# Seven-product units of a SwiGLU layer: sums of products kept in PSUM, partial sums copied out by ScalarE

## The chip, the cores and the metric

The kernel runs on one core of one Trainium2 chip, in one launch. The metric is the device time of that core in microseconds (us); lower is better. The time of before is the median of three runs. Beside it stands one execution that was taken with the hardware profiler; all rows below are from that one.

## The reference

The reference is a decoder trunk of two layers on 512 tokens of width 1024, in float32. Each layer has a first feed-forward half step, three token-mixing branches with an output projection, and a second feed-forward half step. The change touches the feed-forward half steps alone, four in all:

```python
D_MODEL, SEQ, DEPTH, D_FF = 1024, 512, 2, 2816

def swiglu(h, w_gate, w_up, w_down):
    return (jax.nn.silu(h @ w_gate) * (h @ w_up)) @ w_down

for i in range(DEPTH):
    x = x + 0.5 * swiglu(rms_norm(x, ffn1_norm[i]), ffn1_w_gate[i], ffn1_w_up[i], ffn1_w_down[i])
    ...
    x = x + 0.5 * swiglu(rms_norm(x, ffn2_norm[i]), ffn2_w_gate[i], ffn2_w_up[i], ffn2_w_down[i])
return rms_norm(x, final_norm)
```

## The kernel before

Each engine has its own program, written out by hand with semaphores; there is no scheduler. A float32 product is made of three matmuls: an operand is split into a high part (ScalarE copies it to the rounded type) and a low part (VectorE subtracts), and TensorE adds high by high, high by low and low by high.

The weights of a feed-forward step come in units of 256 columns (1 MB each). Gate and up units alternate: an even unit makes 256 columns of the gate (tile `gs`), the odd one behind it the same columns of up (`us`). The 22 gate and up units stand in three parts; after each part come four down units (`columns`, line 584), which add the part's share to `xT`. The first part (6 units) is multiplied in the plain way. The units of the other two parts, 8 each, so 16 in a step and 64 in all, are multiplied by `unit7`: the input (1024 by 512) and the unit's weights (1024 by 256) are cut into 2 by 2 blocks, and the four blocks of the result come from seven products of blocks instead of eight (the scheme of Strassen and Winograd). A product is 12 matmuls of 128 by 128 by 256 (line 632). The factors are sums of blocks: `s_hi`, `s_lo` for the input, made once a step, and per unit the weight blocks B11, B21, B22 and the weight sums T1 to T4, which VectorE makes (`t_sums`), ScalarE rounds (`hi_b1`, `hi_t123`, `hi_rest`) and VectorE subtracts (`lo_first`, `lo_rest`).

TensorE writes the seven products of unit n to seven column ranges of `psum[n % 2]` and `side[n % 2]` (two PSUM banks each, so a unit has four and its neighbour the other four). The sums of products are made afterwards: ScalarE copies one product to SBUF (`p1_copy`, line 1154), and VectorE makes four additions (lines 1710, 1715, 1716, 1722), each with one operand in PSUM, two of them only to hold partial sums (`u2`, `u34`). Line 1060 (ScalarE) applies silu to `gs`, line 1726 (VectorE) multiplies `us` by `gs`, line 1117 (ScalarE) rounds the result (`up_hi`), line 1620 (VectorE) makes its low part (`act_lo_part`), which the down units read.

Within a unit the order of each engine's queue is the order in its `unit7` code: VectorE does `lo_first(n + 1)`, two of the additions with `lo_rest(n + 1)` between, `t_sums(n + 2)`, and the last addition; ScalarE does the high parts of units n + 1 and n + 2 around its copy. SyncE loads unit n + 3 when unit n is done (`load7`, line 402), as that unit's buffer is then free. TensorE waits at the head of a unit for the two PSUM pairs to be free and for the low parts, and at the third, sixth and seventh products for further low parts.

Of the kernel before, what the change touches and what calls it, by code (L numbers as in the profile page):

```python
# [22 lines left out]
ALU = mybir.AluOpType  # L23
ACT = mybir.ActivationFunctionType

P = 128
# [49 lines left out]
def trunk(nc, x, ffn1_norm, ffn1_w_gate, ffn1_w_up, ffn1_w_down, mix_norm, w_in, b_gate, b_ln_g,  # L76
# [46 lines left out]
    with ExitStack() as ctx:  # L123
# [41 lines left out]
        u2, p1_copy = wide[:, 0:HALF], wide[:, HALF:2 * HALF]  # L165
        u34 = acc
# [143 lines left out]
        p1_copied = sem("p1_copied")  # L310
# [236 lines left out]
        def _(pe):  # L547
# [79 lines left out]
            def product(o, col, x, w_h, w_l):  # L627

                for k in range(KH):
                    b = slice((x * KH + k) * HALF, (x * KH + k + 1) * HALF)  # L630
                    for n, (l, r) in enumerate(((w_h, s_hi), (w_h, s_lo), (w_l, s_hi))):
                        mm = nc.tensor.matmul(o[:, col:col + HALF], l(k), r[:, b], start=k == 0 and n == 0,  # L632
                                              stop=k == KH - 1 and n == 2)
# [338 lines left out]
        def _(act):  # L972
# [75 lines left out]
            def ffn(layer, gain, last):  # L1048
# [63 lines left out]

                def up_hi(i):
                    counts["ev1"].next()
                    counts["se1"].next()
                    act.wait_ge(act_made, counts["act"].next())
                    nc.scalar.activation(pair(act_hi, i), us[:, :], ACT.Copy).then_inc(act_hi_made, 1)
# [17 lines left out]
                for b, (p0, p1) in enumerate(PART_PAIRS):  # L1135
                    n0, k = PART_AT[b], 2 * (p1 - p0)
                    if b > 0:
                        for n in range(n0, n0 + k):
                            m = counts["unit7"].now()
                            counts["unit7"].next()  # L1140
                            if n == n0:

                                done(n - 1)
                                hi_b1(n + 1)
                                hi_t123(n + 1)
                            elif n % 2:

                                counts["ev0"].next()
                                act.wait_ge(side_evacuated[0], counts["se0"].next())
                                silu()  # L1150
                            else:
                                up_hi((n - n0) // 2 - 1)
                            act.wait_ge(product_done, 6 * m + 1)
                            nc.scalar.activation(p1_copy, side[n % 2][:, S:S + HALF], ACT.Copy).then_inc(p1_copied, 1)
                            if n < n0 + k - 1:
                                if n > n0:
                                    done(n - 1)
                                hi_rest(n + 1)
                            else:
                                split_d(k, 0)  # L1160
                            if n < n0 + k - 2:
                                act.wait_ge(product_done, 6 * m + 2)
# [3 lines left out]
                            counts["unit"].next()  # L1166
                        up_hi(p1 - p0 - 1)
# [78 lines left out]
            for layer in range(DEPTH):  # L1246
# [100 lines left out]
                counts["sd1"].next()  # L1347

# [92 lines left out]
        def _(dve):  # L1441
# [3 lines left out]
                                           "l0", "l1", "l2", "s_hi", "t", "acc_hi", "pool_hi")}  # L1445
# [127 lines left out]
            def ffn(layer, own, gain, last):  # L1573
# [44 lines left out]
                def act_lo_part(i):  # L1618
                    dve.wait_ge(act_hi_made, counts["act_hi"].next())
                    nc.vector.tensor_tensor(pair(act_lo, i), us[:, :], pair(act_hi, i).bitcast(F32),  # L1620
                                            ALU.subtract).then_inc(act_ready, 1)

                def inner(i):
# [23 lines left out]
                    nc.vector.tensor_tensor(us[:, :], us[:, :], gs[:, :], ALU.mult).then_inc(act_made, 1)  # L1647
                    if opening and first:
                        split()
# [3 lines left out]
                def t_sums(n):  # L1653
                    w_raw, w_lo_, t, t_lo, w = buffers7(n, s0)
# [7 lines left out]
                    dve.wait_ge(t_made, counts["t"].next())  # L1662
                    nc.vector.tensor_tensor(tile7(t, T4_), b[:, 1, :, 0, :], tile7(t, T2_), ALU.subtract).then_inc(t_made, 1)
# [29 lines left out]
                def two_halves(t):  # L1693
                    return t.rearrange("p (h t) -> p h t", h=2)

                def twice(t):
                    return t.unsqueeze(1).broadcast_to([P, 2, HALF])

                def unit7(b, n, n0, k, pending):
# [15 lines left out]
                    chain(nc.vector.tensor_tensor(two_halves(u34[:, :]), two_halves(psum[s][:, S:2 * S]), twice(u2), ALU.add))  # L1715
                    evac(s, nc.vector.tensor_tensor(dst[:, 3 * HALF:], psum[s][:, 3 * HALF:], u34[:, 0:HALF], ALU.add))
                    if pending is not None:
                        act_lo_part(pending)
                    if n < n0 + k - 2:
                        t_sums(n + 2)  # L1720
                    done()
                    v_ = side_out(s, nc.vector.tensor_tensor(dst[:, HALF:3 * HALF], side[s][:, 0:S], u34[:, :], ALU.add))
                    if s == 1:
                        dve.wait_ge(side_evacuated[1], v_)
                        dve.wait_ge(silu_made, counts["silu"].next())
                        nc.vector.tensor_tensor(us[:, :], us[:, :], gs[:, :], ALU.mult).then_inc(act_made, 1)
# [3 lines left out]
                for b, (p0, p1) in enumerate(PART_PAIRS):  # L1730
                    n0, k = PART_AT[b], 2 * (p1 - p0)
                    if b > 0:
                        pending = None
                        for n in range(n0, n0 + k):
                            unit7(b, n, n0, k, pending)
                            pending = (n - n0) // 2 if n % 2 else None
                        act_lo_part(p1 - p0 - 1)
# [400 lines left out]
```

## Time and profile before

| | us |
|---|---|
| median of 3 runs (2280.94 to 2281.43) | 2281.3 |
| the profiled execution, device time | 2281.07 |
| its span, first to last instruction | 2279.3 |
| TensorE busy | 2269.5 |
| VectorE busy | 1535.5 |
| ScalarE busy | 854.3 |
| GpSimd busy | 30.5 |

The span is what the profile shows; some 1.8 us of the device time lie around it. A busy TensorE is a row of matmuls whose recorded ends overlap the next one's start, so the start-to-start distance, not the duration of one, is its price. The durations of VectorE and ScalarE include a tail that overlaps the next instruction of the same engine; from start to start is again the price in a full queue.

### The profile page before, as it was taken

To read this page: it belongs to the slowest core of one execution; us is meant where nothing else is said; L and a number is where in the kernel's file an instruction comes from. 1 tells how busy PE (TensorE), PEld (TensorE's weight loads), DVE (VectorE), ACT (ScalarE), POOL (GpSimd) and SP (SyncE) were. 2 spreads that over 40 slices of the span, in tenths; PEclk is the share of its full clock that TensorE was granted. 3 is DMA by queue.
4 is the path that set the end of the run, shared out by engine and by line. 5 is a ranking of instruction groups with operands and counts; after the bars stand their busy time and mean duration, and the time that the engine had idled before them with its cause. 6 is when DMAs were issued, how large, how long until landed. Compare 5 with 4: busy or idle time off the path is not lost.

```text
span 2279.3 us, 31164 instructions
## 1 busy us (share of the span) xinstructions
PE 2269.5 (100%) x13365; PEld 1989.0 (87%) x13365; DVE 1535.5 (67%) x1728; ACT 854.3 (37%) x936; POOL 30.5 (1%) x70
## 2 busy tenths in 40 slices
PE   9999999999999999999999999999999999999998
PEld 8898998888888888989888989888888888899897
DVE  6895977545543668959568959675554455698694
ACT  5443433323522334424334424342344224344342
POOL 5000000000000000000000000000000000000000
PEclk9999999999999999999999999999999999999999
DMA  5333233321223332323323333342212333233232
GB/s 163 97 93 129 75 111 116 93 78 62 79 83 99 117 97 88 112 93 112 102 89 105 98 106 97 107 134 66 83 52 82 102 116 93 78 109 128 75 113 71
DMA packets 231392, 222.66 MB, mean 98 GB/s; under 512 B 4208, under 2 KB 229600, under 8 KB 231264
## 3 DMA queue, kind: packets, MB, share of 16 engines
q1 hardware_dynamic: 225744, 215.29, 29.9%
q10 hardware_dynamic: 5520, 5.51, 0.8%
q8 instruction: 99, 1.62, 0.3%
q14 instruction: 29, 0.24, 0.0%
HBM read 218.69 MB, written 2.10 MB: 97 GB/s over the span
## 4 chain that ended last, share of the span: by engine, by line
PE 99%; DMA 0%; DVE 0%; ACTq 0%; DVEq 0%; issue 0%; ACT 0%
PE psum L584 56%; PE psum L632 16%; PE side L632 12%; PE psum L852 6%; PE psum L786 2%; PE side L584 1%; PE psum L596 1%; PE side L909 1%; PE side L869 1%; DMA x_in<-in_x_dram 0%; PE side L894 0%; PE side L889 0%; PE psum L734 0%; PE side L797 0%; PE side L877 0%; PE side L766 0%
## 5 line engine op out<-in xcount | busy, mean ns | idle before, releaser
L584 PE MATMUL psum<-h_hi,w_hi 128*128 128x512 f32 x928 | 361.9, 390 | 0.0
L584 PE MATMUL psum<-h_hi,w_lo 128*128 128x512 f32 x928 | 361.1, 389 | 0.0
L584 PE MATMUL psum<-h_lo,w_hi 128*128 128x512 f32 x928 | 361.1, 389 | 0.0
L1465 DVE TENSOR_TENSOR w_lo<-raw,w_hi 128x2048 fp32r<-128x2048 f32 (+2 forms) x123 | 239.4, 1946 | 81.4 <-ACT w_hi L985 80.7
L632 PE MATMUL psum<-s_hi,hi 128*128 128x256 f32 x1024 | 289.8, 283 | 0.0
L632 PE MATMUL psum<-s_lo,hi 128*128 128x256 f32 x1024 | 289.8, 283 | 0.0
L985 ACT ACTIVATE w_hi<-raw 128x2048 fp32r<-128x2048 f32 (+2 forms) x123 | 200.9, 1633 | 229.7 <-PE psum L584 198.6
L584 PE MATMUL psum<-act_hi,w_lo 128*128 128x512 f32 x704 | 273.9, 389 | 0.0
L1094 ACT ACTIVATE hi<-t_sum 128x1536 fp32r<-128x1536 f32 (+1 forms) x128 | 134.2, 1054 | 267.7 <-DVE t_sum L1660 267.7
L584 PE MATMUL psum<-act_hi,w_hi 128*128 128x512 f32 x576 | 224.1, 389 | 0.0
L584 PE MATMUL psum<-act_lo,w_hi 128*128 128x512 f32 x576 | 224.1, 389 | 0.0
L632 PE MATMUL psum<-s_hi,t_lo 128*128 128x256 f32 x768 | 217.3, 283 | 0.0
L632 PE MATMUL side<-s_lo,hi 128*128 128x256 f32 x768 | 217.3, 283 | 0.0
L632 PE MATMUL side<-s_hi,hi 128*128 128x256 f32 x768 | 217.3, 283 | 0.0
L584 PEld LDWEIGHTS psum<-h_hi,w_lo 128*128 128x128 f32 x928 | 174.2, 188 | 36.2
L584 PEld LDWEIGHTS psum<-h_hi,w_hi 128*128 128x128 f32 x928 | 174.2, 188 | 36.1 <-issue 0.2
L584 PEld LDWEIGHTS psum<-h_lo,w_hi 128*128 128x128 f32 x928 | 174.2, 188 | 36.0
L632 PEld LDWEIGHTS psum<-s_hi,hi 128*128 128x128 f32 x1024 | 196.6, 192 | 0.0
L632 PEld LDWEIGHTS psum<-s_lo,hi 128*128 128x128 f32 x1024 | 196.6, 192 | 0.0
L1532 DVE SCALAR_TENSOR_TENSOR xT<-psum,xT 128x1024 f32<-128x1024 f32 x53 | 64.9, 1224 | 139.6 <-PE psum L584 139.3
L584 PEld LDWEIGHTS psum<-act_hi,w_lo 128*128 128x128 f32 x704 | 132.1, 188 | 27.4
L632 PEld LDWEIGHTS side<-s_lo,hi 128*128 128x128 f32 x768 | 147.4, 192 | 0.3
(285 smaller groups left out, 4317.6 us busy)
## 6 DMA issues: line engine op xcount, KB each, us to landing
raw<-in_ffn_w_up_dram SPq DMA_DIRECT2D x44, 1024.0 KB, 5.4
raw<-in_ffn_w_gate_dram SPq DMA_DIRECT2D x43, 1024.0 KB, 5.4
raw<-in_w_in_dram SPq DMA_DIRECT2D x42, 1024.0 KB, 5.3
raw<-in_ffn_w_down_dram SPq DMA_DIRECT2D x32, 1024.0 KB, 5.0
raw<-in_ffn_w_down_dram SPq DMA_DIRECT2D x16, 768.0 KB, 4.3
raw<-in_w_in_dram SPq DMA_DIRECT2D x24, 512.0 KB, 4.1
raw<-in_w_out_dram SPq DMA_DIRECT2D x8, 1024.0 KB, 5.0
raw<-in_w_proj_b_dram SPq DMA_DIRECT2D x8, 512.0 KB, 3.4
```

Source lines behind the costliest of these rows:

```text
L584: mm = nc.tensor.matmul(dst[:, c * S:(c + 1) * S], l[:, a], r[:, b], start=first and k == ks[0] and n == 0, stop=last and k == ks[-1] and ...
L596: mm = nc.tensor.matmul(o, l[:, k * P:(k + 1) * P], r[:, k * S:(k + 1) * S], start=(k == 0 and n == 0), stop=(k == KD - 1 and n == 2))
L632: mm = nc.tensor.matmul(o[:, col:col + HALF], l(k), r[:, b], start=k == 0 and n == 0, stop=k == KH - 1 and n == 2)
L786: mm = nc.tensor.matmul(d, l[:, k * S + t * P:k * S + (t + 1) * P], w[:, part, k], start=(k == 0 and m == 0), stop=(k == KD - 1 and m == 2))
L852: mm = nc.tensor.matmul(psum[0][:, c * S:(c + 1) * S], l[:, k * UNIT_N + c * P:k * UNIT_N + (c + 1) * P], r[:, k * S:(k + 1) * S], start=( ...
L869: nc.tensor.matmul(outs[b][h * HQ:(h + 1) * HQ, col:col + k1 - k0], t[rows_of(b), q + h * HQ:q + (h + 1) * HQ], t[rows_of(b), k + k0:k + k ...
L909: mm = nc.tensor.matmul(side[1][rows_of(b), KEYS + q0:KEYS + q1], v[:, col:col + HEAD_DIM], pT[b][:, c0:c0 + q1 - q0], start=(m == 0), sto ...
L985: nc.scalar.activation((home[0] if home else w_hi[s])[:, 0:k * n], raw[s][:, 0:k * n], ACT.Copy).then_inc(hi_made, 1)
L1094: nc.scalar.activation(dst, src, ACT.Copy).then_inc(hi_made, 1)
L1465: nc.vector.tensor_tensor(lo[:, a], raw[s][:, a], hi[:, a].bitcast(F32), ALU.subtract).then_inc(split_made, 1)
L1532: i_ = nc.vector.scalar_tensor_tensor(x_, src, scale, x_, ALU.mult, ALU.add)
```

## The change

TensorE now adds the products of a sum in PSUM: `product(..., add=True)` starts its accumulation on what stands there. A unit uses three column ranges: `psum[.., 0:256]` takes A11 B11, then S2 T2, S3 T3 and A22 T4 on top; `side[.., 512:768]` takes S1 T1, then S4 B22; `side[.., 0:256]` takes A12 B21. Between the additions ScalarE copies what stands there so far (`copy_product`: `p1_copy`, `u2`, `p5_copy`), and TensorE waits for each copy (`product_copied`) before it adds the next product to that range. VectorE takes the block of the corner after S3 T3 (`corner_made`), for which TensorE waits before its last product. Two of VectorE's additions go; the two blocks left in `side` are taken in one. ScalarE takes the last block, with silu in an even unit (`take_last`), and does the rest of the silu in two pieces (`silu_rest`). In VectorE's queue the sums of weights of unit n + 2 (`t_sums_first`) now stand ahead of the corner, and the product of gate and up (`times_gate`) at the head of the next even unit. In the last unit of a part, `split_d(k, 0)`, which rounds the first down unit's weights, now stands on ScalarE between the first and the second copy. The number of matmuls, their shapes and the loads stay.

```diff
-        u2, p1_copy = wide[:, 0:HALF], wide[:, HALF:2 * HALF]
-        u34 = acc
+        p1_copy, u2, p5_copy = wide[:, 0:HALF], wide[:, HALF:2 * HALF], acc[:, 0:HALF]
...
-                        mm = nc.tensor.matmul(o[:, col:col + HALF], l(k), r[:, b], start=k == 0 and n == 0,
+                        mm = nc.tensor.matmul(o[:, col:col + HALF], l(k), r[:, b], start=not add and k == 0 and n == 0,
...
                 pe.wait_ge(part_made, 3 * m + 1)
-                product(o2, 2 * HALF, A11_, w(B11_), b_lo(0, 0)).then_inc(product_done, 1)
-                product(o, HALF, A12_, w(B21_), b_lo(1, 0)).then_inc(product_done, 1)
+                product(o, 0, A11_, w(B11_), b_lo(0, 0)).then_inc(product_done, 1)
                 pe.wait_ge(part_made, 3 * m + 2)
-                product(o, 0, S2_, w(T2_), t_lo(T2_)).then_inc(product_done, 1)
-                product(o, 2 * HALF, S3_, w(T3_), t_lo(T3_)).then_inc(product_done, 1)
-                product(o, 3 * HALF, S1_, w(T1_), t_lo(T1_)).then_inc(product_done, 1)
+                product(o2, 2 * HALF, S1_, w(T1_), t_lo(T1_)).then_inc(product_done, 1)
+                pe.wait_ge(product_copied, 3 * m + 1)
+                product(o, 0, S2_, w(T2_), t_lo(T2_), add=True).then_inc(product_done, 1)
+                product(o2, 0, A12_, w(B21_), b_lo(1, 0)).then_inc(product_done, 1)
+                pe.wait_ge(product_copied, 3 * m + 2)
+                product(o, 0, S3_, w(T3_), t_lo(T3_), add=True).then_inc(product_done, 1)
+                unit()
+                pe.wait_ge(product_copied, 3 * m + 3)
+                product(o2, 2 * HALF, S4_, w(B22_), b_lo(1, 1), add=True).then_inc(product_done, 1)
                 pe.wait_ge(part_made, 3 * m + 3)
-                product(o2, 0, A22_, w(T4_), t_lo(T4_)).then_inc(product_done, 1)
-                unit()
-                product(o2, HALF, S4_, w(B22_), b_lo(1, 1)).then_inc(unit_done, 1)
+                pe.wait_ge(corner_made, m + 1)
+                product(o, 0, A22_, w(T4_), t_lo(T4_), add=True).then_inc(unit_done, 1)
...
+                def copy_product(to, from_, products):
+                    act.wait_ge(product_done, products)
+                    nc.scalar.activation(to, from_, ACT.Copy).then_inc(product_copied, 1)
+                def take_last(n):
+                    done(n)
+                    t, f = (us, ACT.Copy) if n % 2 else (gs, ACT.Silu)
+                    nc.scalar.activation(t[:, HALF:2 * HALF], psum[n % 2][:, 0:HALF], f).then_inc(evacuated[n % 2], 1)
+                def silu_rest():
+                    nc.scalar.activation(gs[:, 0:HALF], gs[:, 0:HALF], ACT.Silu)
+                    nc.scalar.activation(gs[:, 2 * HALF:], gs[:, 2 * HALF:], ACT.Silu).then_inc(silu_made, 1)
...
+                            else:
+                                take_last(n - 1)
+                                act.wait_ge(side_evacuated[1 - n % 2], counts[f"se{1 - n % 2}"].next())
+                                if n % 2:
+                                    silu_rest()
+                            copy_product(p1_copy, psum[n % 2][:, 0:HALF], 6 * m + 1)
+                            if n == n0:
                                 hi_t123(n + 1)
+                            elif n % 2 == 0:
                                 up_hi((n - n0) // 2 - 1)
+                            if n == n0 + k - 1:
+                                split_d(k, 0)
+                            copy_product(u2, psum[n % 2][:, 0:HALF], 6 * m + 3)
+                            copy_product(p5_copy, side[n % 2][:, 2 * HALF:3 * HALF], 6 * m + 2)
                             if n < n0 + k - 1:
                                 hi_rest(n + 1)
...
                             if n < n0 + k - 2:
-                                act.wait_ge(product_done, 6 * m + 2)
+                                act.wait_ge(product_done, 6 * m + 4)
                                 hi_b1(n + 2)
                                 act.wait_ge(product_done, 6 * m + 5)
                                 hi_t123(n + 2)
...
+                    if pending is not None:
+                        times_gate()
                     if n < n0 + k - 1:
                         lo_first(n + 1)
                     else:
                         split_d(k, 0)
-                    dve.wait_ge(product_done, 6 * m + 3)
-                    dve.wait_ge(p1_copied, m + 1)
-                    chain(nc.vector.tensor_tensor(wide[:, :].rearrange("p (q t) -> p q t", t=HALF)[:, 0:3 + 4 * s:2 + 4 * s, :],
-                                                  two_halves(psum[s][:, 0:S]), twice(p1_copy), ALU.add))
+                    if n > n0:
+                        done()
+                    if n < n0 + k - 2:
+                        t_sums_first(n + 2)
+                    dve.wait_ge(product_done, 6 * m + 5)
+                    dve.wait_ge(product_copied, 3 * m + 3)
+                    dve.wait_ge(act_made, counts["act"].now())
+                    dve.wait_ge(act_ready, counts["act_lo"].now())
+                    nc.vector.tensor_tensor(dst[:, 3 * HALF:], psum[s][:, 0:HALF], p5_copy, ALU.add).then_inc(corner_made, 1)
+                    if n < n0 + k - 2:
+                        t_sum_last(n + 2)
                     if n < n0 + k - 1:
                         lo_rest(n + 1)
-                    dve.wait_ge(product_done, 6 * m + 5)
-                    chain(nc.vector.tensor_tensor(two_halves(u34[:, :]), two_halves(psum[s][:, S:2 * S]), twice(u2), ALU.add))
-                    evac(s, nc.vector.tensor_tensor(dst[:, 3 * HALF:], psum[s][:, 3 * HALF:], u34[:, 0:HALF], ALU.add))
+                    dve.wait_ge(product_done, 6 * m + 6)
+                    side_out(s, nc.vector.tensor_tensor(two_blocks(dst), two_blocks(side[s][:, :]), two_halves(wide[:, 0:S]), ALU.add))
                     if pending is not None:
                         act_lo_part(pending)
-                    if n < n0 + k - 2:
-                        t_sums(n + 2)
-                    done()
-                    v_ = side_out(s, nc.vector.tensor_tensor(dst[:, HALF:3 * HALF], side[s][:, 0:S], u34[:, :], ALU.add))
-                    if s == 1:
...
-                        nc.vector.tensor_tensor(us[:, :], us[:, :], gs[:, :], ALU.mult).then_inc(act_made, 1)
```

## Rows read from the trace of the kernel before

**Rows 1.** The page: span and busy time of each engine.
```profile
span 2279.3 us, 31164 instructions
PE 2269.5 (100%) x13365; PEld 1989.0 (87%) x13365; DVE 1535.5 (67%) x1728; ACT 854.3 (37%) x936; POOL 30.5 (1%) x70
```

**Rows 2.** Busy time of each engine over one part of eight units.
```profile
core 0: us, PE busy (x) PEld busy (x) DVE busy (x) ACT busy (x) POOL busy (x), PEclk, DMA share, GB/s
891.02:971.66 80.64, 80.64 (x674) 80.64 (x673) 73.67 (x87) 35.66 (x44) 0.00 (x0) 1.00 0.32 100
```

**Rows 3.** Timeline of TensorE: heads of two units, and a unit's third product.
```profile
890.99 0.28 PE L632 MATMUL side<-s_hi,hi 128*128 128x256 f32 x1
...
901.06 0.28 PE L632 MATMUL side<-s_hi,hi 128*128 128x256 f32 x1
...
934.06 0.19 PEld L632 LDWEIGHTS psum<-s_hi,hi 128*128 128x128 f32 x1
934.18 0.28 PE L632 MATMUL psum<-s_hi,hi 128*128 128x256 f32 x1
```

**Rows 4.** Timeline of VectorE in the second unit of that part.
```profile
908.46 0.69 DVE L1715 TENSOR_TENSOR acc<-psum,wide 128x512 f32<-128x512 f32 x1 [0.86 <-PE psum L632]
```

**Rows 5.** Timeline of VectorE in the fourth and fifth unit of that part.
```profile
924.34 1.22 DVE L1669 TENSOR_TENSOR raw_lo<-raw,hi 128x1024 fp32r<-128x1024 f32 x1
925.47 1.75 DVE L1672 TENSOR_TENSOR t_lo<-t_sum,hi 128x1536 fp32r<-128x1536 f32 x1
927.14 0.68 DVE L1710 TENSOR_TENSOR wide<-psum,wide 128x512 f32<-128x512 f32 x1
...
928.47 0.69 DVE L1681 TENSOR_TENSOR raw_lo<-raw,hi 128x512 fp32r<-128x512 f32 x1
929.07 0.68 DVE L1715 TENSOR_TENSOR acc<-psum,wide 128x512 f32<-128x512 f32 x1
929.79 0.42 DVE L1716 TENSOR_TENSOR wide<-psum,acc 128x256 f32<-128x256 f32 x1
930.13 1.22 DVE L1658 TENSOR_TENSOR t_sum<-raw 128x1024 f32<-128x1024 f32 x1
931.38 0.69 DVE L1660 TENSOR_TENSOR t_sum<-t_sum,raw 128x512 f32<-128x512 f32 x1
932.10 0.69 DVE L1663 TENSOR_TENSOR t_sum<-raw,t_sum 128x512 f32<-128x512 f32 x1
...
934.70 1.22 DVE L1669 TENSOR_TENSOR raw_lo<-raw,hi 128x1024 fp32r<-128x1024 f32 x1
```

**Rows 6.** Groups of ScalarE's instructions, by form: copies of 256, 1024 and 2048.
```profile
L1154 ACT ACTIVATE wide<-side 128x256 f32<-128x256 f32 x64 | 23.4, 365 | 0.0
L1117 ACT ACTIVATE act_hi<-wide 128x1024 fp32r<-128x1024 f32 x32 | 33.9, 1060 | 89.8 <-DVE wide L1726 89.8
L1094 ACT ACTIVATE hi_d<-raw 128x2048 fp32r<-128x2048 f32 x8 | 15.2, 1903 | 0.0
```

**Rows 7.** Timelines of SyncE and ScalarE: two loads, and the high parts behind them.
```profile
901.25 0.37 SPq L402 DMA_DIRECT2D raw<-in_ffn_w_up_dram  x1
...
906.81 1.06 ACT L1094 ACTIVATE hi<-raw 128x1024 fp32r<-128x1024 f32 x1 [1.56 <-DMA raw<-in_ffn_w_up_dram]
...
1402.41 0.37 SPq L402 DMA_DIRECT2D raw<-in_ffn_w_gate_dram  x1
...
1408.69 1.06 ACT L1094 ACTIVATE hi<-raw 128x1024 fp32r<-128x1024 f32 x1 [0.59 <-DMA raw<-in_ffn_w_gate_dram]
```

**Rows 8.** Timeline of TensorE in the projection: a weight load released late.
```profile
604.24 0.39 PE L584 MATMUL psum<-ya_hi,w_lo 128*128 128x512 f32 x1
604.44 0.19 PEld L584 LDWEIGHTS psum<-yc_hi,w_hi 128*128 128x128 f32 x1 [0.23 <-issue]
604.47 0.47 PE L584 MATMUL psum<-yc_hi,w_hi 128*128 128x512 f32 x1
...
604.78 0.40 PE L584 MATMUL psum<-yc_lo,w_hi 128*128 128x512 f32 x1
```

More of the change, by code:

```diff
@@ L309, in trunk @@
         t_made = sem("t_made")
-        p1_copied = sem("p1_copied")
+        product_copied = sem("product_copied")
+        corner_made = sem("corner_made")
         part_made = sem("part_made")
@@ L625, in open_ffn, with product @@
                 columns(o, unit(), h_hi, h_lo, range(KD), True, True, need=need_h).then_inc(unit_done, 1)
-            def product(o, col, x, w_h, w_l):
+            def product(o, col, x, w_h, w_l, add=False):
                 for k in range(KH):
@@ L631, in product @@
                     for n, (l, r) in enumerate(((w_h, s_hi), (w_h, s_lo), (w_l, s_hi))):
-                        mm = nc.tensor.matmul(o[:, col:col + HALF], l(k), r[:, b], start=k == 0 and n == 0,
-                                              stop=k == KH - 1 and n == 2)
+                        mm = nc.tensor.matmul(o[:, col:col + HALF], l(k), r[:, b], start=not add and k == 0 and n == 0,
+                                              stop=k == KH - 1 and n == 2, skip_group_check=True)
                 return mm
@@ L1111, in hi_rest @@
                     hi(tile7(w, B22_), blocks(w_raw)[:, 1, :, 1, :])
+                def copy_product(to, from_, products):
[5 more added lines that the diff above has]
+                    nc.scalar.activation(t[:, HALF:2 * HALF], psum[n % 2][:, 0:HALF], f).then_inc(evacuated[n % 2], 1)
+                    counts[f"ev{n % 2}"].next()
+                def silu_rest():
+                    nc.scalar.activation(gs[:, 0:HALF], gs[:, 0:HALF], ACT.Silu)
+                    nc.scalar.activation(gs[:, 2 * HALF:], gs[:, 2 * HALF:], ACT.Silu).then_inc(silu_made, 1)
                 def up_hi(i):
-                    counts["ev1"].next()
-                    counts["se1"].next()
                     act.wait_ge(act_made, counts["act"].next())
@@ L1166, in ffn @@
                             counts["unit"].next()
+                        take_last(n0 + k - 1)
+                        counts["se1"].next()
                         up_hi(p1 - p0 - 1)
@@ L1347, in _ @@
                 counts["sd1"].next()
+                counts["se1"].next(4)
                 def head_hi(n):
@@ L1444, in _ @@
                                            "head", "gate", "merged", "pooled", "y", "half", "scored_b", "unit7",
-                                           "l0", "l1", "l2", "s_hi", "t", "acc_hi", "pool_hi")}
+                                           "l0", "l1", "l2", "s_hi", "t", "acc_hi", "pool_hi", "act", "act_lo")}
             counts |= {k: Count(1) for k in ("ev0", "ev1", "se0", "se1")}
@@ L1621, in act_lo_part @@
                                             ALU.subtract).then_inc(act_ready, 1)
+                    counts["act_lo"].next()
                 def inner(i):
@@ L1647, in inner @@
                     nc.vector.tensor_tensor(us[:, :], us[:, :], gs[:, :], ALU.mult).then_inc(act_made, 1)
+                    counts["act"].next()
                     if opening and first:
@@ L1653, in t_sums, with t_sums_first @@
                 def t_sums(n):
+                    t_sums_first(n)
+                    t_sum_last(n)
+                def t_sums_first(n):
                     w_raw, w_lo_, t, t_lo, w = buffers7(n, s0)
@@ L1662, in t_sums, with t_sum_last @@
                     dve.wait_ge(t_made, counts["t"].next())
+                def t_sum_last(n):
+                    w_raw, w_lo_, t, t_lo, w = buffers7(n, s0)
+                    b = blocks(w_raw)
                     nc.vector.tensor_tensor(tile7(t, T4_), b[:, 1, :, 0, :], tile7(t, T2_), ALU.subtract).then_inc(t_made, 1)
@@ L1691, in split_d, with two_blocks, times_gate, unit7 @@
                         counts["l0"].next(16)
[L1693 to L1699, printed above, removed]
+                def two_blocks(t):
+                    return t.rearrange("p (q t) -> p q t", t=HALF)[:, 0:3:2, :]
+                def times_gate():
+                    dve.wait_ge(evacuated[1], counts["ev1"].now())
+                    dve.wait_ge(side_evacuated[1], counts["se1"].now())
+                    dve.wait_ge(silu_made, counts["silu"].next())
+                    nc.vector.tensor_tensor(us[:, :], us[:, :], gs[:, :], ALU.mult).then_inc(act_made, 1)
+                    counts["act"].next()
+                def unit7(n, n0, k, pending):
                     s = n % 2
@@ L1734, in ffn @@
                         for n in range(n0, n0 + k):
-                            unit7(b, n, n0, k, pending)
+                            unit7(n, n0, k, pending)
                             pending = (n - n0) // 2 if n % 2 else None
+                        done()
+                        times_gate()
                         act_lo_part(p1 - p0 - 1)
```

16 lines of the change are left out of this document (3 added, 13 removed).

## The prediction

> **What bounds the kernel now.** I read the page's head first: TensorE is busy for 2269.5 of the 2279.3 us of the span, VectorE for two thirds, ScalarE for little over a third [rows 1]. So I asked how full TensorE is just where the change works. The table by stretch over one part of eight units shows 80.64 us busy of 80.64, at a granted clock of 1.00, its 2.4 GHz level [rows 2]. A busy TensorE may still stall between overlapping matmuls, so I read starts instead of durations: the heads of two neighbouring units stand at 890.99 and 901.06, 10.07 us apart [rows 3]. A unit is 7 x 12 = 84 matmuls; 10.07 / 84 = 0.12 us each, and 0.12 is also the distance from one start to the next in the middle of a unit, at the head of a product that carries a wait [rows 3]. All heads and waits of before therefore cost nothing: the 64 units take 64 x 84 x 0.12 = 645 us with no gap in them that another order of sums could close.
>
> VectorE is the other engine to look at. From one `lo_first` to the next it takes 934.70 - 924.34 = 10.36 us with no idle time in between [rows 5]: slightly longer than TensorE's 10.08, so it falls behind within a part, by 0.3 us a unit of this kind. TensorE doesn't wait for it, since what it makes late is needed a unit later.
>
> **The change, part by part.** Times below count from a unit's first matmul.
>
> TensorE keeps 84 matmuls of the same shape: 0.00 us. Accumulating on an earlier product is what eleven of a product's twelve matmuls do already at 0.12 us [rows 3], so the first of an added product costs the same.
>
> TensorE gets four new waits a unit: before the third, fifth, sixth and seventh product, on three copies and the corner. What is queued behind each is all the rest of TensorE's work, so any lateness goes straight to the end. When is each due? A product's first weight load starts 0.12 ahead of its matmul [rows 3], so the four are due at 2.88, 5.76, 7.20 and 8.64, less 0.12: 2.76, 5.64, 7.08 and 8.52. When does a product's end reach another engine? VectorE, idle, started at 908.46 on the fifth product of the unit that began at 901.06 [rows 4]: 7.40, which is 0.20 behind the 5 x 1.44 us of five products. So the ends are seen at 1.64, 3.08, 4.52, 5.96, 7.40, 8.84 and 10.28. No row shows TensorE waiting for such a copy in a unit; I take 0.05 us for the signal back (a quarter of the 0.20, which holds the end of a matmul as well), with 0 and 0.20 as the bounds.
>
> - First copy: 1.64 + 0.37 [rows 6] + 0.05 = 2.06, due 2.76. Spare 0.70.
> - Second copy: 4.52 + 0.37 + 0.05 = 4.94, due 5.64. Spare 0.70. The third follows it: at most 5.31, due 7.08. Spare 1.77.
> - Corner: 7.40 + 0.42 [rows 5] + 0.05 = 7.87, due 8.52. Spare 0.65.
>
> These hold if the two engines stand ready. ScalarE in an even unit: `take_last` 0.37 from 0.20 on, the first copy to 2.01, then `up_hi` of 1.06 [rows 6], which waits for the multiplication by the gate. That starts on VectorE at about 0.62 and takes 1.13, as other forms of 1024 elements do from start to start [rows 5]: seen at 1.8, so `up_hi` is over at 3.1, before 4.52. In an odd unit the silu pieces of 256 and 512 elements (between 0.37 and 1.06 each by the neighbouring sizes [rows 6]) stand in front of the first copy: from 0.57 on, 0.74 to 2.12, so the copy starts at 1.64, or at 2.69 by the far bound; by size, between the rows, the pieces make about 1.0, and the copy is in time. In the last unit `split_d(k, 0)` goes in behind the first copy: 1.90 [rows 6] from 2.01 to 3.91, again before 4.52; its transfer was issued units earlier, and VectorE's half of the split, which the first down unit needs at 10.08, has six microseconds. In the first unit it is `hi_t123` that stands there, 1536 elements, less than the 1.90.
>
> VectorE in an even unit, by starts in rows 5: multiplication 0.62 to 1.75, `lo_first` 1.13 + 1.67 to 4.55, then `t_sums_first(n + 2)`, which was behind the sums and now stands ahead of the corner. It waits for a load that SyncE issues at the unit's start. In the second unit the load was issued at 901.25, that is 0.19, and ScalarE, idle, started on it at 906.81: 5.75 [rows 7]. From there 1.25 + 0.72 [rows 5] makes 7.72, a little past 7.40, and the corner is seen at 7.72 + 0.42 + 0.05 = 8.19: spare 0.33. This is the tightest place. The latest of the loads has its high part at 1408.69 - 1402.41 + 0.19 = 6.47 [rows 7]: the corner then comes at 8.91, 0.39 late. Behind the corner come `t_sum_last` 0.72, `lo_rest` 1.20, the sum of two blocks 0.60, the low part of the activations 1.13 [rows 5]: 7.72 + 0.34 + 3.65 = 11.7, which is 1.6 into the next unit, an odd one that has no multiplication, so VectorE catches up at its wait for the load. The additions that go take 0.68 + 0.69 us a unit, two times 64 by 0.69 = 88 us of VectorE's 1535.5; two more copies a unit, the last block and the cut silu add about 70 us to ScalarE's 854.3. Neither engine's sum is on the path.
>
> A late release costs more than the lateness. In the projection one weight load was held until 604.44; the matmuls stand at 604.24, 604.47 and 604.78, so 0.54 us for two that take 0.45 at their usual 0.227: 0.08 more, as the weights of the first were not in place [rows 8]. The late load above costs 0.39 + 0.08 = 0.47 us.
>
> The sum: 2281.07 (the profiled execution, 1.8 of it around the span) + 0.00 for the matmuls + 0.47 for one late load of the forty = 2281.5. The median of the runs is 0.2 above the profiled execution, so this is no change. For this kernel 0.2% is 4.6 us, about the least that a measurement can tell.
>
> **Rivals.**
>
> *The corner comes late as a rule (slower).* If VectorE's chain ahead of the corner, or the load, takes 0.33 us longer than I read, TensorE waits in every unit that loads, 40 in all (the first, seventh and eighth of a part have no load to wait for in front of the corner). The load of 6.47 in all of them would give 40 x 0.47 = 19 us: 2300. It decides from about 0.36 us: 40 x (0.03 + 0.08) = 4.4. For it: the spare is the smallest of all. Against it: the load of 5.75 is what the rows show where ScalarE was idle, and the signal's bound of 0.20 eats only 0.15 of 0.33.
>
> *Each new wait leaves the weight load uncovered (slower).* TensorE runs ahead in its queue; if a wait that is met only 0.7 us ahead, not a unit ahead, still holds back the weight load behind it, each pays the 0.08 of rows 8: 4 x 64 x 0.08 = 20 us, 2302. For it: no wait of before in a unit was met so late. Against it: in rows 8 the release came at the very end of the matmul before.
>
> *The copies don't overlap the product beside them (slower).* A unit's seven products had seven ranges; now four share one and two another, so three copies and the corner are taken while TensorE works on its other bank. If nothing overlapped, 3 x 0.37 + 0.42 [rows 5, 6] = 1.53 us would stand in each unit's path: 64 x 1.53 = 98 us, 2379. Against it: in before too ScalarE and VectorE take 64 copies and additions out of PSUM while TensorE writes another bank, and the part stays at 80.64 of 80.64 [rows 2]. The Trainium skill, "Perfetto Trace Analysis", section Matmuls, advises that independent groups rotate through different banks so that taking out one overlaps the next group's matmuls. By that rule a unit with fewer ranges is the worse one; the trace agrees with the overlap, but shows no unit in which a range is taken up again so soon.
>
> *VectorE's lag was costing something (faster).* It loses 10.36 - 10.08 a unit [rows 3, 5], and the change takes some 1.4 us of work from it. To gain 4.6 us TensorE must have waited for it; the part's 80.64 of 80.64 [rows 2] leaves nothing, and the 9.8 us without matmuls in the span [rows 1] would have to shrink, which lie outside these parts. It would give at best some 0.1 us off, 2281.0.
>
> **Numbers.** No change with copies in time 0.86; corner late as a rule 0.06; weight loads uncovered 0.04; copies that don't overlap 0.01; something gained that I don't see 0.03. Predicted 2281.5. The likeliest alone leaves out 0.14, so the range is its own: below, the fastest run less a little, 2280.5; above, the spare of the corner used up in the 40 units so that each pays a late release without lateness, 40 x 0.08 = 3.2, on top of the sum: 2284.7, rounded to 2285. Faster by over 0.2%: 0.03; within: 0.86; slower: 0.11.
>
> **What the profile after would show.** Unit heads 10.08 us apart and a part of 80.64 if I am right; VectorE about 90 us less busy, ScalarE about 70 more, TensorE the same count of matmuls. The corner addition should start at 7.4 in units without a load and near 7.7 in those with one, and TensorE's waits on ScalarE should not appear. A gap ahead of the seventh product of a unit would be the first rival, small gaps ahead of the third and fifth the second. I'd be wrong if ScalarE or VectorE stood further behind than their queues say, most of all in an even unit, where both carry the pair's activations.

## The result, and the profile after

The changed kernel takes 2284.62 us (median of 16 runs, 2282.87 to 2286.31), the kernel before beside it 2280.96 (16 runs, 2280.79 to 2281.49): a ratio of 1.0016, 95% interval 1.0009 to 1.0023. That is 3.66 us more, within the 0.2% that was called no change and within the range, but 3.1 us above the time named. The runs scatter over 3.4 us where those of before scatter over 0.7, and 5 of the 16 lie above the 2285 that ends the range: something that differs from run to run has come in, and costs.

The page of the profiled execution (2284.38 us, 3.3 over that of before), its span, busy times and, last, the chain that ended last by engine:

```profile
span 2282.7 us, 31412 instructions
...
PE 2271.0 (99%) x13365; PEld 1990.0 (87%) x13365; DVE 1450.4 (64%) x1600; ACT 919.4 (40%) x1160; POOL 30.8 (1%) x70
...
PE 98%; DMA 1%; DVE 0%; issue 0%; DVEq 0%; POOL 0%; ACT 0%; POOLq 0%
```

Against [rows 1]: the same 13365 matmuls, VectorE 85 us less busy, ScalarE 65 more, the span 3.4 us longer. The chain has 1% of DMA in it. The same part as in [rows 2], by stretch (columns as there):

```profile
893.18:973.82 80.64, 80.64 (x673) 80.63 (x672) 63.76 (x72) 43.48 (x71) 0.00 (x0) 1.00 0.32 104
```

TensorE is as full as before, at the same granted clock of 1.00, while VectorE went from 73.67 to 63.76 us and ScalarE from 35.66 to 43.48. So the 3.4 us don't lie in this part. TensorE's waits say where to look (line waited for, us in total, times, longest); line 632 is the products of the units, line 1752 VectorE's addition of the corner:

```profile
PE psum L632 <- DVE wide L1752: 2.2, 3, 0.8
PE psum L712 <- POOL ident L500: 1.7, 1, 1.7
```

The wait of 1.7 us lies at the very start, ahead of all units; the other is the changed kernel's own, and there is none on ScalarE. Reading all 64 units by starts, four of them have a gap, each ahead of the seventh product: units 10, 13, 46 and 60 (counted from 1), with 0.99, 1.08, 0.98 and 0.33 us from one matmul to the next, and 0.19 to the one behind it, where 0.12 is usual. Lost: (0.87 + 0.96 + 0.86 + 0.21) + 4 x 0.07 = 3.2 of the 3.4 us.

Unit 13 (first matmul at 275.67) and the head of the unit behind it (286.77), timeline of VectorE:

```profile
276.29 1.23 DVE L1730 TENSOR_TENSOR wide<-wide 128x1024 f32<-128x1024 f32 x1 [0.22 <-ACT wide L1126]
277.43 1.22 DVE L1699 TENSOR_TENSOR raw_lo<-raw,hi 128x1024 fp32r<-128x1024 f32 x1
278.56 1.75 DVE L1702 TENSOR_TENSOR t_lo<-t_sum,hi 128x1536 fp32r<-128x1536 f32 x1
282.71 1.23 DVE L1684 TENSOR_TENSOR t_sum<-raw 128x1024 f32<-128x1024 f32 x1 [2.40 <-DMA raw<-in_ffn_w_gate_dram]
283.97 0.69 DVE L1686 TENSOR_TENSOR t_sum<-t_sum,raw 128x512 f32<-128x512 f32 x1
284.70 0.42 DVE L1752 TENSOR_TENSOR wide<-psum,acc 128x256 f32<-128x256 f32 x1
...
292.57 1.23 DVE L1684 TENSOR_TENSOR t_sum<-raw 128x1024 f32<-128x1024 f32 x1 [0.98 <-DMA raw<-in_ffn_w_up_dram]
293.83 0.69 DVE L1686 TENSOR_TENSOR t_sum<-t_sum,raw 128x512 f32<-128x512 f32 x1
294.56 0.43 DVE L1752 TENSOR_TENSOR wide<-psum,acc 128x256 f32<-128x256 f32 x1
```

Timeline of TensorE at the seventh product of unit 13:

```profile
284.19 0.28 PE L632 MATMUL side<-s_hi,raw_lo 128*128 128x256 f32 x1
285.27 0.35 PE L632 MATMUL psum<-s_hi,hi 128*128 128x256 f32 x1 [0.80 <-DVE wide L1752]
285.47 0.28 PE L632 MATMUL psum<-s_lo,hi 128*128 128x256 f32 x1
```

VectorE has done the low parts and stands idle for 2.40 us until the load is there; the corner, queued behind the two sums that need the load, starts 284.70 - 275.67 = 9.03 into the unit, and TensorE, due at 275.67 + 8.64 = 284.31, goes on at 285.27, 0.96 late. In the next unit the corner starts 294.56 - 286.77 = 7.79 in, and nothing waits.

The load itself, in the view of the DMA from 274.5 to 282.6, in slices of 0.2 us (below, queues with their packets, MB and share of the engines, then the transfer with its us from issue to landing):

```profile
GB/s 0 0 0 0 0 0 0 0 0 0 0 20 96 20 56 96 116 329 369 359 445 364 359 369 364 359 379 374 329 248 46 25 25 20 25 25 25 15 0 0
...
q1 hardware_dynamic: 1040, 1.05, 42.8%
q8 instruction: 1, 0.02, 0.7%
...
raw<-in_ffn_w_gate_dram SPq DMA_DIRECT2D x1, 1024.0 KB, 6.8
```

At 360 to 380 GB/s the megabyte is nearly over when the rate falls to 25, about a fifteenth, for some 1.6 us: as if one of sixteen engines were still at its share. The trace has sixteen landings for it: fifteen 4.98 to 5.39 us into the unit, the last at 6.95. The Trainium skill ("DMA: Bandwidth & Descriptors", section "Why a DMA increments its semaphore by 16 and not by 1") says that a transfer runs on up to sixteen engines that end independently, and that only the full count means that all has landed; these sixteen landings agree. And beside the 1040 packets of the load there is one of another queue, an instruction fetch of 16 KB.

### The profile page after: what moved, and what is told of

Same layout as the page of the kernel before. It is cut to its first block, busy times and chain, and to the rows that moved or that the text cites. A ratio compares the mean times of both kernels' runs of the same rounds, so it can differ in the third digit from the quotient of the medians.

```text
span 2282.7 us, 31412 instructions
## 1 busy us (share of the span) xinstructions
PE 2271.0 (99%) x13365; PEld 1990.0 (87%) x13365; DVE 1450.4 (64%) x1600; ACT 919.4 (40%) x1160; POOL 30.8 (1%) x70
## 4 chain that ended last, share of the span: by engine, by line
PE 98%; DMA 1%; DVE 0%; issue 0%; DVEq 0%; POOL 0%; ACT 0%; POOLq 0%
PE psum L584 56%; PE psum L632 16%; PE side L632 12%; PE psum L856 6%; PE psum L790 2%; PE side L584 1%; PE psum L596 1%; PE side L913 1%; DMA raw<-in_ffn_w_up_dram 1%; PE side L873 1%; PE psum L738 0%; PE side L898 0%; PE side L893 0%; PE side L801 0%; DMA raw<-in_ffn_w_gate_dram 0%; PE side L881 0%
## 5 line engine op out<-in xcount | busy, mean ns | idle before, releaser
L632 PEld LDWEIGHTS side<-s_hi,hi 128*128 128x128 f32 x768 | 147.5, 192 | 0.0
```

## The experiments

My theory: the mechanism is the one of the first rival (the corner behind a load), met only where a load's last share comes late, and that share is late when an instruction packet falls into its load. Rivals: VectorE's or ScalarE's own queues are late; the waits cost something by themselves; the late loads come from outside the kernel.

**again.** The changed kernel as it is, to see whether the same units stall.

> The changed kernel as it is, once more, for a second profile and its scatter. Theory (a load that lands late holds the weight sums, and they hold the corner): its profile has a few gaps ahead of the seventh product of a unit, in other units than the first profile (there the second, fifth and second-to-last loading unit of a part: 0.99, 1.08, 0.98 and 0.33 us between two matmuls that should stand 0.12 apart), in sum 2 to 6 us; median 2284.6, scatter 3 us. Rival (the four new waits cost something of their own): gaps at the heads of the third, fifth and sixth products too, the same in each run, and the same units stall as in the first profile.

2283.82 us (11 runs, 2282.31 to 2286.54) against 2280.98 (21 runs): 1.0012, interval 1.0003 to 1.0021. In the profiled execution gaps ahead of the seventh product, and nowhere else, in units 10, 13, 43, 46 and 60 (1.61 the longest), 3.6 us in all. The expectation that they would be other units was wrong, and here the rival had it right: four of the five are those of the first profile. But there are no gaps at the third, fifth and sixth products, which the rival needed too. Which loads are late is for the most part fixed by the program; how late, and so the time, changes from run to run.

**early_load.** The load of unit n goes out when the sixth product of unit n - 3, the last reader of its buffer, is done: 1.44 us earlier.

```diff
+                m0 = load7.units
+                load7.units += 2 * (PART_PAIRS[2][1] - PART_PAIRS[1][0])
...
-                            free7[n][0](free7[n][1])
+                            u = n - 3 - PART_AT[b]
+                            if u >= 0:
+                                sp.wait_ge(product_done, 6 * (m0 + 2 * (p0 - PART_PAIRS[1][0]) + u) + 6)
+                            else:
+                                free7[n][0](free7[n][1])
                             load7(src, index7(n))
```

> The changed kernel, but a unit's load is issued when the sixth product of the unit three before it is done (the last that reads the buffer) and not when that whole unit is done: 1.44 us earlier for 40 loads, nothing else changed. Theory: loads land at about 4.1 us into the unit, the late ones at 5.5, the corner addition stands at 7.4 to 7.5 everywhere and no gap is left: 2281.0, within 0.3 of before, with the scatter of before. Rival (the new waits cost something of their own, or ScalarE's copies do): stays at 2284 to 2285.

2281.11 us (11 runs, 2280.69 to 2281.91): 1.0001, interval 0.9992 to 1.0010. No gap in any unit, span 2279.2. The same unit 13 (first matmul at 274.56), timeline of VectorE:

```profile
279.13 1.22 DVE L1692 TENSOR_TENSOR t_sum<-raw 128x1024 f32<-128x1024 f32 x1
280.38 0.69 DVE L1694 TENSOR_TENSOR t_sum<-t_sum,raw 128x512 f32<-128x512 f32 x1
282.02 0.42 DVE L1760 TENSOR_TENSOR wide<-psum,acc 128x256 f32<-128x256 f32 x1 [0.95 <-PE psum L640]
```

The sums no longer wait for a load, and the corner starts at 7.46, where it waits for the product itself. So nothing of the change costs anything that shows, as long as the load comes earlier.

**late_load.** The same 40 loads, held until the first product of the next unit is done (about 1.64 us later).

```diff
...
+                            u = n - 3 - PART_AT[b]
                             free7[n][0](free7[n][1])
+                            if u >= 0:
+                                sp.wait_ge(product_done, 6 * (m0 + 2 * (p0 - PART_PAIRS[1][0]) + u + 1) + 1)
                             load7(src, index7(n))
```

> The changed kernel, but each of the same 40 loads is issued 1.64 us later, when the first product of the next unit is done. Theory: every load lands at about 7.0, the sums end at 7.0 + 0.08 + 1.97 = 9.1, the corner is seen at about 9.5 where 8.5 is due: 1.0 to 1.1 us and 0.08 for the uncovered weight load in 40 units, 43 to 47 us, so about 2326 us, and 3 to 4 us more or less for late loads. Rival (the load is hidden, the waits cost): 2284 to 2286.

2330.09 us (4 runs, 2327.10 to 2330.55): 1.0211, interval 1.0195 to 1.0226; 46 us above the changed kernel, where some 42 were expected. The waits of TensorE's matmuls on the corner, in all 40 units:

```profile
PE psum L639 <- DVE wide L1759: 39.0, 40, 2.1
```

Those of its weight loads:

```profile
PEld psum L639 <- issue: 45.9, 40, 2.3
```

The load decides when the corner comes, and TensorE pays for each microsecond beyond the spare. In the profiled execution the 40 gaps come to 45.3 us over the usual 0.12, and the matmuls behind them to 40 x 0.07. One unit pays some 1.5 us more: behind its gap of 2.41 us, the longest of the 40, the granted clock fell to 0.50, the 1.2 GHz level, and the next matmuls stood 0.21 apart instead of 0.12 until it was back at 1.00, 3.4 us later (columns as in [rows 2]):

```profile
1307.13:1310.40 3.27, 3.27 (x15) 3.27 (x16) 2.35 (x4) 1.31 (x2) 0.00 (x0) 0.50 0.00 0
```

No gap of the changed kernel was that long (1.61 at most), and its clock stood at 1.00 in all units.

**split_ahead.** `split_d(k, 0)` ahead of ScalarE's first copy instead of behind it, in the last unit of a part.

```diff
+                            if n == n0 + k - 1:
+                                split_d(k, 0)
                             copy_product(p1_copy, ...)
...
-                            if n == n0 + k - 1:
-                                split_d(k, 0)
```

> The changed kernel, but in the last unit of a part the rounding of the first down unit's weights stands ahead of the first copy instead of behind it. Theory: after the silu pieces ScalarE starts it at about 1.5 and ends at 3.4, the first copy is seen at about 3.8 where 2.76 is due: 1.0 and 0.08 us in 8 units, 8 to 9 us: 2293. Rival (this place doesn't matter): 2284.6.

2290.96 us (4 runs, 2289.20 to 2291.83): 1.0043, interval 1.0028 to 1.0058; 6.3 to 7.1 above the two medians of the changed kernel, where 8 to 9 were expected. The eighth of the 64 units, the last of its part, timeline of ScalarE:

```profile
181.91 1.90 ACT L1098 ACTIVATE hi_d<-raw 128x2048 fp32r<-128x2048 f32 x1
183.72 0.37 ACT L1120 ACTIVATE wide<-psum 128x256 f32<-128x256 f32 x1
```

The timeline of TensorE there, at the third product:

```profile
183.36 0.28 PE L632 MATMUL side<-s_hi,t_lo 128*128 128x256 f32 x1
184.14 0.39 PE L632 MATMUL psum<-s_hi,hi 128*128 128x256 f32 x1 [0.50 <-ACT wide L1120]
184.36 0.28 PE L632 MATMUL psum<-s_lo,hi 128*128 128x256 f32 x1
```

Eight units lose (0.66 + 0.10) each, 6.1 us, beside five late loads (the copy is 0.66 late where 1.0 was expected). So the placement of the split, one part of the change, is worth 6 us; in the changed kernel, with the split behind the copy, there is no gap at this product.

**sums_behind.** The sums of weights of unit n + 2 go behind the corner again; ScalarE rounds them in the next unit.

```diff
-                    if n < n0 + k - 2:
-                        t_sums_first(n + 2)
                     dve.wait_ge(product_done, 6 * m + 5)
...
                     if pending is not None:
                         act_lo_part(pending)
+                    if n < n0 + k - 2:
+                        t_sums(n + 2)
...
-                            if n == n0:
+                            if n < n0 + k - 1:
                                 hi_t123(n + 1)
```

> The changed kernel with the weight sums of unit n + 2 behind the corner, the low parts and the sum of two blocks in VectorE's queue, and ScalarE's high parts of these sums moved from the end of a unit to behind the first copy of the next. Loads as in the changed kernel, late ones too. Theory: the corner no longer has a load in front of it; it stands at 7.4 in every unit, no gap is left, 2281.0 to 2281.3. Rival (the change has a cost of its own besides the load): 2283 or more; or the second copy, now behind the high parts and the activations in even units at 4.4 of 4.5, comes late: 0.1 to 0.5 us in 24 units, 2284 to 2293.

2281.04 us (11 runs, 2280.75 to 2281.54) against 2281.25 (17 runs): 1.0000, interval 0.9991 to 1.0009. The late loads are still there, and in the same units 10, 13, 46 and 60: they land 6.64, 6.88, 6.97 and 6.60 into the unit, in the changed kernel 6.86, 6.95, 6.85 and 6.20. No unit has a gap. Unit 13 (first matmul at 274.36), timeline of VectorE:

```profile
278.86 1.75 DVE L1700 TENSOR_TENSOR t_lo<-t_sum,hi 128x1536 fp32r<-128x1536 f32 x1
281.82 0.42 DVE L1748 TENSOR_TENSOR wide<-psum,acc 128x256 f32<-128x256 f32 x1 [1.20 <-PE psum L632]
```

The corner starts at 7.46 although the load is as late as before. A late load costs only because the corner is queued behind the sums that need it.

**copy_behind.** Two more copies of 512 elements on ScalarE, 1.06 us from start to start, ahead of the first copy in every unit; what they write is not read.

```diff
+        spare = at("spare", 46 * KB_, S)
...
+                            act.wait_ge(product_done, 6 * m + 1)
+                            nc.scalar.activation(psum[n % 2][:, S:2 * S], s_hi[:, 0:S].bitcast(F32), ACT.Copy)
+                            nc.scalar.activation(spare[:, :], s_hi[:, S:2 * S].bitcast(F32), ACT.Copy)
                             copy_product(p1_copy, psum[n % 2][:, 0:HALF], 6 * m + 1)
```

> The changed kernel with two more ScalarE copies of 512 elements between the end of a unit's first product and its first copy (they write ranges that nothing reads): 1.04 us. By the spare of 0.70 that I worked out for the first copy it is seen 0.34 late in all 64 units, and the weight load is uncovered for 0.08: 27 us over the changed kernel, 2311. If the signal back to TensorE costs nothing: 0.29 + 0.08, 24 us; if it costs 0.20: 0.49 + 0.08, 36 us. Rival (a new wait leaves the weight load uncovered even when it is met in time): the same, but then the changed kernel had to show gaps at the third product, which it doesn't.

2305.62 us (4 runs, 2304.68 to 2307.37): 1.0106, interval 1.0090 to 1.0121; 21.0 to 21.8 above the two medians of the changed kernel, where 27 were expected. The nineteenth unit, an odd one (first matmul at 918.51), timeline of ScalarE:

```profile
920.21 0.60 ACT L1169 ACTIVATE psum<-s_hi 128x512 f32<-128x512 f32 x1 [1.12 <-PE psum L633]
920.75 0.62 ACT L1170 ACTIVATE spare<-s_hi 128x512 f32<-128x512 f32 x1
921.27 0.36 ACT L1121 ACTIVATE wide<-psum 128x256 f32<-128x256 f32 x1
```

The timeline of TensorE there, at the third product:

```profile
921.27 0.28 PE L633 MATMUL side<-s_hi,t_lo 128*128 128x256 f32 x1
921.69 0.39 PE L633 MATMUL psum<-s_hi,hi 128*128 128x256 f32 x1
921.91 0.28 PE L633 MATMUL psum<-s_lo,hi 128*128 128x256 f32 x1
```

The waits of its weight loads:

```profile
PEld psum L633 <- ACT wide L1121: 19.6, 64, 0.4
```

A delay of 1.06 shows as a gap of 0.42 here and of 0.36 in the units whose copy starts at 1.64 instead of 1.70 without the delay; less the usual 0.12, that is 0.30 and 0.24. The first copy's spare is so 0.76 or 0.82 us (0.70 predicted). Beyond it TensorE pays 0.10 more at the next matmul (0.22 instead of 0.12). In this execution, the slowest of the four, the 64 gaps lose 16.7 us and the matmuls behind them 64 x 0.10, 23 in all; its span is 22.9 over that of the changed kernel. Within the spare, TensorE pays nothing.

**phase, phase16, phase32.** 64, 16 or 32 more transposes at the start of TensorE's program, so that its later instructions are fetched at another point of the units.

```diff
-            keep_running(14)
+            keep_running(14 + 64)
```

> The changed kernel with 64 more transposes among those that TensorE runs at the very start (128 more instructions of its stream); nothing else changed. They cost some 7 to 13 us at the start, which the head of the first unit shows. The point is which units stall. Theory (one 16 KB fetch of instructions falls on one of the sixteen shares of a load, and TensorE's stream is what is fetched, 256 instructions at a time): half a fetch is shifted, 64 x 0.12 = 7.7 us, so the fetches that stood 9 to 9.8 us into a unit now stand at 1.3 to 2.1, inside a load: the gaps stand in units 4, 11, 14, 28, 34, 37, 51 and 54 of the 64 (counted from 1) or most of them, and no longer in units 10, 13, 46 and 60. Rival (the late loads belong to the memory or to the place in the layer): the gaps stay in units 10, 13, 43, 46 and 60.

> The changed kernel with 16 more transposes among those at the start of TensorE's stream (32 more instructions), for the place of the gaps alone. Theory (a late load is one that a fetch of instructions falls into): gaps ahead of the seventh product in other units than 10, 13, 43, 46 and 60 (counted from 1), and every unit with a gap of over 0.2 us has an instruction packet between its load's issue and its landing; loads without one land by 5.8 us. Rival (memory, or chance): gaps in units without such a packet too.

> The same with 32 more transposes (64 more instructions). Theory: again other units, and every gap of over 0.2 us with an instruction packet in its load. Rival: gaps without one.

phase: 2289.04 us (6 runs, 2287.95 to 2289.90), 1.0034, interval 1.0022 to 1.0046, of which the transposes are 6.7 to 7.0: the first unit begins that much later. phase16: 2282.64, phase32: 2285.96, one run each. The stalls moved with TensorE's instructions: gaps that stand out from the usual 0.12 are in unit 51 for phase (1.05), in 6 and 36 for phase16 (0.21, 0.75), in 3, 6 and 44 for phase32 (0.15, 0.15, 0.82), all at the seventh product, and in none of 10, 13, 43, 46 and 60. Less is lost in them, too: 0.9 to 1.1 us a kernel, against 3.2 and 3.6 in the two profiles of the changed kernel, by nothing but more transposes ahead of the first unit.

Unit 6 is another case. Its load lands at 5.7 there, in time, but VectorE starts the first sum 0.45 behind the landing, in all six executions counted below, where it is 0.09 to 0.10 in all other units. Why isn't known; it costs 0.2 us at most.

Of the eight units that were named for phase only 51 stalled, and 37 by a trace. The fetches didn't fall where the expectation had them, 1.3 to 2.1 into these units: in 28, 34 and 37 the packet starts at 0.2 to 0.7, in 4, 51 and 54 at 4.7 to 5.0, in 11 and 14 before the unit. The load of phase's unit 51, DMA view:

```profile
q8 instruction: 1, 0.02, 0.9%
...
raw<-in_ffn_w_gate_dram SPq DMA_DIRECT2D x1, 1024.0 KB, 6.7
```

Nine executions issue the load where the change has it, 0.2 into the unit, 40 loads each. Six are the changed kernel twice, split_ahead and the three phases; the other three are the kernel before, sums_behind and copy_behind. The table sorts the loads by the first instruction packet of 16 KB that starts between the unit's first matmul and the landing:

| the packet starts, us into the unit | loads of the six | landed later than 5.9 us | loads of the other three | landed later than 5.9 us |
|---|---|---|---|---|
| no instruction packet | 156 | 0 (latest 5.79) | 70 | 1 (5.96, before, unit 4) |
| packets of 8 KB alone | 5 | 0 | 4 | 0 |
| ahead of 1.0 | 21 | 7 | 14 | 6 |
| 1.2 to 3.7 | 11 | 11 | 6 | 6 |
| from 4.4 on | 47 | 1 | 26 | 0 |

Of the 84 loads of the six with a packet, 19 were late, and what separates them from the other 65 is mostly when the packet starts: in the middle of the load all were late, near its end one of 73. The limits of the groups were drawn after the times had been seen, on the six; the other three agree. The groups recur in the same units (10, 13 and 60 are most of those in the middle), but in the three phases, where these units have no such packet, their loads are in time.

## Why the prediction was right, and where its size was off

*TensorE's matmuls and the four waits: 0.00.* Right. A part without a late load is 80.64 us of 80.64, and early_load and sums_behind, with the same products, copies and waits, tie with before. The second rival (each wait uncovers a weight load) would have added 20 us, the third (no overlap) 98: neither is there.

*The dues and the spares.* Right within 0.12. The first copy starts 1.70 into unit 13 and 1.64 into unit 10 (1.64 predicted), the second 4.52 (4.52), the corner 7.46 without a wait for a load (7.40), 7.79 behind a load in time (near 7.7). The first copy's spare is 0.76 to 0.82 by copy_behind (0.70 predicted).

*VectorE some 90 us less busy, ScalarE some 70 more.* 85 and 65, and worth nothing, as said: TensorE paid for neither in the kernel before, so the fourth rival had nothing to gain.

*"The tightest place", the corner behind a load.* Right in place and price: every gap of the changed kernel is there. By the prediction's own sum, a load that lands at 6.95 starts the first of the weight sums at 7.04; 1.97 for the two sums, 0.42 and 0.05 make 9.48 against 8.52, so 0.96 late, which is what the trace shows. The extra for an uncovered weight load was taken as 0.08; it is 0.07.

*"0.47 us for one late load of the forty".* This is the term that was mis-sized: 3.2 us, by four loads, three of them some 0.9 late. The distribution of landings was read from one execution of before, where the latest high part stood at 6.47 [rows 7]. One execution bounds neither how often a load comes late nor how late, and in before a late one cost TensorE nothing, so the times of before said nothing of them either. Even that execution had a second load beyond 6 us, in unit 54 (6.23), which the sum passed over; and as the late loads move with the instruction stream, the trace of before couldn't have named those of the changed kernel. The first rival had the mechanism but put it in all 40 units; it came in four or five, and late_load shows what all 40 would have cost, with still later loads.

*The range.* That 2284.62 lies within it is luck. Its upper end was made from another cause, 40 units that each pay 0.08 without being late; what was measured is four or five units that pay up to 1.6. Nothing in the range bounds that: 5 of the first 16 executions, and 1 of the 11 of again, lie above 2285. With the same units in the three phases about 1 us was lost, near the 0.47 of the sum.

What stays open: that an instruction packet on the engines of the DMA holds one share of a load back rests on the count (over the nine executions 17 of 17 with a packet in the middle of the load, 1 of 226 without any), on the shape (one share of sixteen late) and on stalls that move with TensorE's instruction stream. The trace doesn't say on which of the sixteen engines a packet ran, so that the packet is the cause isn't shown. Nor is it why only 13 of the 35 loads with a packet ahead of 1.0 us were late, or why the last share of unit 13 came 1.56 us behind the fifteenth when the packet's own record is 0.94 us long. That the late load is what costs, and only through the order of VectorE's queue, is shown by sums_behind, early_load and late_load.

## What to carry to other kernels

A wait that is met 0.7 us ahead of its due time costs a full TensorE nothing, so an order of sums can be traded for copies freely as long as each wait's spare is worked out; the spare has to be taken against the worst landing of a transfer over many runs, not the usual one. Which loads come late can change with something as remote as the number of instructions ahead of them, so a time within such a scatter says little of the change itself. Where TensorE waits for one small instruction, look at what stands ahead of it in its engine's queue: work that waits for a DMA belongs behind it, or the DMA has to be issued earlier. A scatter of runs that grows with a change, here from 0.7 to 3.4 us, says that something that varies from run to run has come onto the path, even when the median hardly moves.

## What the runs showed of the hardware

The profile counts instruction fetches among the work of the sixteen DMA engines, beside the loads: 16 KB packets on a queue of their own, 99 in the changed kernel, 0.9 to 2.2 us each. Loads of 1 MB that landed by 5.8 us without one (5.96 the one exception in nine executions) landed as late as 7.5 with one; those with one in their middle, 17 in nine executions, all landed later than 6.1.

From the start of a ScalarE copy of 256 elements to the matmul that waited for it took 0.42 us (183.72 to 184.14, 921.27 to 921.69), from that of VectorE's corner of the same shape 0.57 (284.70 to 285.27): counted from its start, ScalarE's instruction released TensorE 0.15 us sooner, 0.05 of it by the shorter record of the copy (0.37 against 0.42). The sum had taken 0.05 for the signal of both, and the start of the weight load as the due time; for the corner that gave the measured lateness, for the first copy a spare that was 0.06 to 0.12 too small.
